# Width of the filled projection products in a hybrid decoder layer: 128 columns between products of full width, halves of 64 elsewhere

### What does this kernel compute?

```python
def _trunk(x, c, st_wkv, st_pool, st_shift, pos0, prm):
    ...
        h = _ada_norm(x, prm['norm1_g'][l], sh_a, sc_a)
        proj = jnp.einsum('bld,dp->blp', h, prm['w_in'][l])
        y_pool, buf = _pool_mixer(proj[..., :POOL_WIDTH], st_pool[l], pos0, prm['w_pool'][l], prm['pool_scale'][l])
        y_rwkv, S_fin, sh = _rwkv7(proj[..., POOL_WIDTH:], st_shift[l], st_wkv[l], prm['mu_shift'][l],
        ...
        mix = jnp.einsum('blm,md->bld', jnp.concatenate([y_pool, y_rwkv], -1), prm['w_out'][l])
        x = x + (gt_a[:, None, :] * mix).astype(x.dtype)
        h2 = _ada_norm(x, prm['norm2_g'][l], sh_m, sc_m)
        ff = _moe(h2.reshape(B * L, D), prm['w_router'], prm['b_router'],
        ...

def _rwkv7(z, shift_prev, S0, mu, w0, w2, a0, a2, g2, k_k, k_a, r_k, lnx_w, lnx_b):
    ...
    def step(S, inp):
        rt, wt, kt, vt, at, bt = inp
        sa = jnp.einsum('bhij,bhj->bhi', S, at)
        S = S * wt[:, :, None, :] + sa[..., None] * bt[:, :, None, :] + vt[..., None] * kt[:, :, None, :]
        return S, jnp.einsum('bhij,bhj->bhi', S, rt)
```

### What was edited?

`fill` takes a flag. Where it is set, a unit is one product of 128 columns in place of two of 64. It is set in the preparation, after the scan and at the end; the fills between the products of the inverse and inside the scan (F_Z, F_E, F_G, F_U, F_ST) keep the halves. Order and number of the units are the same.

```diff
-            def project(j, k, i):
+            def project(j, k, i, whole):
 
                 if k == 0:
                     pe.wait_ge(ld_w[j], WBASE[j] + 16 * (i + 2))
                     pe.wait_ge(z_done, i + 1)
-                for r in half:
+                for r in (slice(0, P),) if whole else half:
                     m = nc.tensor.matmul(PS[r, j, 0:T], wbuf[:, j, k, r], hT[:, k, :], start=(k == 0),
                                          stop=(k == KT - 1), skip_group_check=True)
...
-            def mixed(j, k, i):
+            def mixed(j, k, i, whole):
...
-                for r in half:
+                for r in (slice(0, P),) if whole else half:
                     nc.tensor.matmul(PS[r, j, 0:T], G["wo"][:, j, k, r], catT[:, k, :], start=(k == 0), stop=False,
                                      skip_group_check=True)
...
-                def fill(n):
+                def fill(n, whole=False):
+
                     for _, (j, k) in zip(range(n), units):
                         if last:
-                            mixed(j, k, i)
+                            mixed(j, k, i, whole)
                         else:
-                            project(j, k, i)
+                            project(j, k, i, whole)
...
-                fill(F_PREP)
+                fill(F_PREP, True)
...
-                fill(F_VT)
+                fill(F_VT, True)
...
-                fill(F_TOK)
+                fill(F_TOK, True)
...
-                fill(F_Y)
+                fill(F_Y, True)
...
-                fill(F_SCAN)
+                fill(F_SCAN, True)
...
-                fill(F_END)
+                fill(F_END, True)
...
-                fill(KT * 3)
+                fill(KT * 3, True)
```

### Where does the old version spend its time?

How to read it: one execution, slowest core, us unless ns; L and a number is a source line. 1 busy time by engine, 2 the same in 40 slices (tenths; PEclk the granted TensorE clock), 3 DMA queues, 4 the chain that set the end, 5 groups by cost and what they waited for, 6 DMA issues and landing times.

```text
span 1864.6 us, 28747 instructions
## 1 busy us (share of the span) xinstructions
PE 1759.8 (94%) x11581; PEld 916.9 (49%) x11581; DVE 533.9 (29%) x1224; ACT 329.2 (18%) x696; POOL 308.0 (17%) x475
## 2 busy tenths in 40 slices
PE   4799999999999998999899999999999999999996
PEld 1357655565555554775343443533535435354352
DVE  1225145545555562014211201112021120111204
ACT  2001123323332331103011010110101100011003
POOL 0020012202220212000000402204022040220401
PEclk8899999999999999999999999999999999999998
DMA  9985268555765673742499999999999999999993
GB/s 300 407 308 140 72 213 259 185 174 189 247 205 157 211 230 94 221 160 91 187 428 427 421 429 428 429 428 424 422 428 428 428 428 425 428 428 428 428 426 150
DMA packets 173849, 573.97 MB, mean 308 GB/s; under 512 B 11811, under 2 KB 103293, under 8 KB 148227
## 3 DMA queue, kind: packets, MB, share of 16 engines
q1 hardware_dynamic: 169582, 563.93, 78.0%
q0 software_dynamic: 3040, 5.90, 1.1%
q10 hardware_dynamic: 1175, 3.40, 0.7%
HBM read 567.78 MB, written 5.65 MB: 308 GB/s over the span
## 4 chain that ended last, share of the span: by engine, by line
PE 43%; DMA 7%; ACT 1%; issue 0%; DVE 0%; SPq 0%; DVEq 0%; ACTq 0%
PE PS L2001 19%; PE PS L2034 12%; DMA ring<-in_w_up 7%; PE PS L1437 5%; PE PS L1988 4%; PE PS L1978 1%; PE PS L2024 1%; PE PS L2059 1%; ACT xs L2069 0%; DVE x L2176 0%; ACT xs L2068 0%; SPq L1426 0%; DVE x L2194 0%; DVEq L1923 0%; ACT ysb L2086 0%
## 5 line engine op out<-in xcount | busy, mean ns | idle before, releaser
L2001 PE MATMUL PS<-ring,xt 128*64 128x512 f32 x2048 | 495.9, 607 | 25.2 <-DMA ring<-in_w_up 24.4
L2001 PEld LDWEIGHTS PS<-ring,xt 128*64 128x64 f32 x2048 | 198.8, 139 | 288.9 <-issue 243.1
L2034 PE MATMUL PS<-ring,att 128*64 128x512 f32 x1024 | 227.5, 593 | 0.0
L766 PE MATMUL PS<-ring 128*64 128x320 f32 x1344 | 219.2, 440 | 2.8 <-DMA ring<-in_w_in 2.8
L2234 POOL TENSOR_TENSOR x<-x,tmp 128x512 f32<-128x512 f32 (+1 forms) x84 | 106.4, 1267 | 603.4 <-DVE tmp L2129 603.4
L2034 PEld LDWEIGHTS PS<-ring,att 128*64 128x64 f32 x1024 | 116.8, 137 | 95.6 <-issue 58.3
L2140 DVE TENSOR_TENSOR sgt<-sgt,PS 64x1024 f32<-64x1024 f32 x16 | 19.4, 1213 | 427.4 <-ACT sgt L2075 427.4
L2129 DVE TENSOR_TENSOR tmp<-PS,catT 128x512 f32<-128x512 f32 (+1 forms) x84 | 57.8, 689 | 277.4 <-PE PS L1988 277.4
L1580 PE MATMUL PS<-catT,ring 128*128 128x320 f32 x384 | 107.3, 441 | 6.7 <-DVE gated_tile L1760 6.7
L766 PEld LDWEIGHTS PS<-ring 128*64 128x64 f32 x1344 | 82.2, 138 | 62.9 <-issue 25.1
L2075 ACT ACTIVATE sgt<-PS 64x1024 f32<-64x1024 f32 x16 | 16.3, 1017 | 539.3 <-PE PS L2001 539.3
(11 more groups left out here) (476 smaller groups left out, 1860.9 us busy)
## 6 DMA issues: line engine op xcount, KB each, us to landing
ring<-in_w_up SPq DMA_DIRECT2D x64, 2048.0 KB, 15.9
ring<-in_w_gate SPq DMA_DIRECT2D x64, 2048.0 KB, 12.5
ring<-in_w_down SPq DMA_DIRECT2D x64, 2048.0 KB, 15.7
ring<-in_w_ada SPq DMA_DIRECT2D x43, 2048.0 KB, 10.4
ring<-in_w_in SPq DMA_DIRECT2D x28, 1024.0 KB, 8.2
ring<-in_w_out SPq DMA_DIRECT2D x16, 1024.0 KB, 9.5
catT<-in_w_ada SPq DMA_DIRECT2D x5, 2048.0 KB, 11.5
ring<-in_w_in SPq DMA_DIRECT2D x1, 3072.0 KB, 21.3
```

The lines of the kernel that those rows point to most:

```text
L766: m = nc.tensor.matmul(PS[r, j, 0:T], wbuf[:, j, k, r], hT[:, k, :], start=(k == 0), stop=(k == KT - 1), skip_group_check=True)
L2001: m = nc.tensor.matmul(PS[C * g:C * g + C, c, :], xt[:, 4 * q + k, :], unit(2 * q + g, FE)[:, k, 512 * c:512 * c + 512], start=(q == 0 and ...
L2034: m = nc.tensor.matmul(PS[C * (c % 2):C * (c % 2) + C, 4 + c // 2, :], att[:, 2 * q + k, :], unit(u, D)[:, k, 512 * c:512 * c + 512], star ...
```

### How fast was the old version?

| What | before |
|---|---|
| median of three runs (lowest to highest) | 1869.06 us (1867.63 to 1871.39) |
| span of the profiled execution | 1864.6 us |
| its device time by the runs | not recorded apart from the three runs |
| mean granted TensorE clock | 0.980 of full speed |
| PE busy, share of the span | 1759.8 us (94%) |
| PEld busy (weight loads) | 916.9 us (49%) |
| DVE, ACT, POOL busy | 533.9, 329.2, 308.0 us |
| filled products (line 766) | 1344 records, 243.6 to 663.3 us, 219.2 us busy |
| DMA over the span | 308 GB/s |
| DMA in slices 21 to 39 of 40 | 421 to 429 GB/s |

### What was predicted before the run?

The prediction took TensorE to bound the eight pairs; switches saved 0.34 + 0.34 + 0.45 = 1.13 us a pair, 9 us in eight pairs, giving 1860.5 us, with 1855.5 to 1866.5 as the range.

### Did it help?

Faster: a run takes 0.55% less time than it did.

The kernel after takes 1858.38 us (median of four runs, 1858.14 to 1858.69), the kernel before 1868.38 us (four runs, 1867.63 to 1871.39). The ratio is 0.9945 with a 95% interval of 0.9931 to 0.9959: 0.55% faster, 10 us by the medians. The prediction was 1860.5 us, in a range of 1855.5 to 1866.5. Part of the 10 us is the spread of the four runs before: 21 later runs of the same kernel, on the chip of the experiments, have a median of 1867.31 us, and against that the kernel after is 8.9 us faster.

A forecast was written before the change was run, and what follows sets the result against it.

The forecast's parts named there:

- TensorE bounds the pairs, and what is saved there arrives at the end: Eight pairs: filled products show 219.2 us busy, PE nearly never idle; TensorE issue saved brings the experts forward by as much.
- A unit is not made cheaper, only switches fall away: Filled units: two full-width products start 0.54 us apart, halves cost the same per unit; only switching between widths is removed.
- 1.13 us a pair, 9 us in all: Sum over the fills of a pair: 0.34 + 0.34 + 0.45 us saved, 9 us in eight pairs.
- The four-unit and the two-unit fill at the end: F_SCAN and F_END: 0.34 us each, from 0.20 at the full product ahead and 0.14 in the four units behind it.
- 0.45 us for three fills between transposes: F_VT, F_TOK and the rest at the end: two units take 1.23 us for 1.08, so each gives back 0.15.
- The fills in the preparation and right behind the scan, put at nothing: F_PREP and F_Y: they only move a switch, so nothing was counted for them.
- Less arrives if the copies under a fill end later than the shorter fill: F_VT: transposes behind start only 1.23 us after it began; waits there for ScalarE are not visible in PE's idle time.
- The strongest way to slower: 22 units in each of eight pairs lose 0.20 us through unhidden wider weight loads, some 35 us, about 1904; slower 0.05.

### Why was the prediction right?

The kernel became 10 us faster (interval 7.7 to 12.9) because TensorE switches less often between products of 64 and of 128 columns: one turn of the loop over the head pairs went from 60.89 to 59.62 us, the eight pairs from 488.4 to 479.9 us, and the stages behind them kept their lengths. The pairs account for 8.5 of the 10 us; the rest lies within the spread of the runs. At a switch the next weights are not loaded under the running product: before, the load of the halves behind a full product started together with their first product after 0.44 us without a load; after, the load of the full-width units started 0.27 us ahead of it. With every unit at full width, also between the halves, going out of halves and back in cost 0.26 us for each fill. The Trainium skill, TensorEngine Tiling (Array Packing), section Key Properties, says that changing the tiling mode drains the engine. The trace fits that by the price and the late load; a drain as such it does not show, since the ends of products are modelled.

- *TensorE bounds the pairs, and what is saved there arrives at the end.* Right. Of 8.5 us gained in the pairs, 8.1 stand in the span of the profiled executions (1864.6 less 1856.5).
- *A unit is not made cheaper, only switches fall away.* Right, and shown. With full width in the preparation fill alone, 8 of the 22 changed units of a pair, the kernel took 1867.59 us beside 1867.31 before (ratio 0.9994 to 1.0014). With all 48 units at full width, the 26 between halves too, it took 1900.45 us, 33 us more than before the change, though it had the fewest products and weight loads of all.
- *1.13 us a pair, 9 us in all.* Right in sum, and in part by luck: a settled turn of the loop gained 1.27 us, but of that the terms of the sum gave 0.86, and 0.41 came from places that it counted at nothing. The four-unit and the two-unit fill at the end, with the full product ahead of each, were put at 0.68 us and gave 0.60 (0.10, 0.15, 0.20 and 0.15): the first of the two products still comes after 64-column products and keeps 0.10 of its 0.20.
- *0.45 us for three fills between transposes.* Mis-sized: they gave 0.02 (behind the first transposes of the preparation), 0.16 (behind the second) and 0.08 (at the pair's end, measured by the start of the next pair's transposes). So these fills gave 0.26. What the sum left out made up for it: the transposes ahead of such fills also paid for the switch, and the first five went from 0.69 to 0.55 us, the next five from 0.69 to 0.61, those at the pair's end from 0.66 to 0.54. The fills in the preparation and right behind the scan, put at nothing, gave 0.05 and about nothing.
- *Less arrives if the copies under a fill end later than the shorter fill.* This happened, at the place named. The first of those fills stayed at 1.21 us where two units are 1.08, because the transposes behind it wait for a copy on ScalarE that ends 0.05 us before their weight load. With a unit more there and one less in the next fill, the two fills and the transposes between them took 3.24 us in place of 3.43.
- *The strongest way to slower: each full-width unit costs the 0.74 us of a lone one, 1904 us.* It did not happen in this change, where four units in a row take 2.15 us. It is what happens where a unit stands alone between halves: 0.73 or 0.74 us each in the kernel with all units at full width.

Left open: with full width only behind the scan the pairs were 5.8 us shorter, near the 6.0 that the switches give, but the timed gain was 1.3 to 5.2 us; the stages behind the pairs, unchanged, were 3.2 us longer in its profiled execution. Of that the experts have 1.8 us, and in them the granted clock stood at the lower of its two levels (1.2 GHz) for 40.4 us in place of 34.3; the 1.4 us of the mixing stays open.

### What carries over to other kernels?

Give work that fills gaps on TensorE the width of the products around it: 128 columns between 128-column products, halves between halves; the price of going out and back was 0.26 us here, half the cost of a unit. Read it between the starts of neighbouring lines in the timeline, since the idle time of PE showed none of it here, and look at whether the weight load starts ahead of its product. Count the neighbour's part too, and check what a shortened fill was covering.

### What was not expected of the hardware?

In the kernel after, one turn of the loop, the first that runs in it, takes 60.90 us (from 297.88 to 358.78) and not 59.62, and holds a stop of 1.01 us in the middle of the inverse's products that the profile puts to issue:

```profile
327.35 0.62 PE L916 MATMUL PS<-inv,abd 128*64 128x64 f32 x14 [1.01 <-issue]
```

It takes back about as much as one pair gains, which is most of the reason why eight pairs gave 8.5 us and not 10.2 (eight times 1.27) in the profiled execution; the first and the last pair, outside the loop, gained 1.1 and 1.0. The same turn of the kernel before took 60.89 us, like its others. The kernel with one unit moved between two fills has the same stop, of 1.15 us, among the same products of the same turn, which speaks against chance; the three other kernels of the experiments do not have it. What TensorE waited for there the trace does not show.
